# Two-layer hybrid decoder step on 8 cores: order of the norms, of the second mixer's drain, of the start and of the output store

**Profiler page.** How to read it: one execution, slowest core, us unless ns; L and a number is a source line. 1 busy time by engine, 2 the same in 40 slices (tenths; PEclk the granted TensorE clock), 3 DMA queues, 4 the chain that set the end, 5 groups by cost and what they waited for, 6 DMA issues and landing times.

```text
span 1108.8 us, 21851 instructions; the slowest of 8 cores (1104.2 to 1108.8 us)
## 1 busy us (share of the span) xinstructions
PE 1072.9 (97%) x8731; PEld 1004.7 (91%) x8731; DVE 544.9 (49%) x1314; ACT 449.6 (41%) x985; POOL 234.2 (21%) x304
## 2 busy tenths in 40 slices
PE   6899999999999999999999998999999999999995
PEld 6899999999999999999999697999999977999995
DVE  4636446446355364554553556667654446233302
ACT  5334344354353443443443434555543346232201
POOL 3413313223134043231331003111100032000001
PEclk9999999999999999999999989999999998899998
DMA  9617236435362352352315074665556433479871
GB/s 277 172 51 195 63 101 158 132 113 134 100 158 81 121 158 82 120 140 68 103 42 179 6 245 145 185 179 184 163 170 180 136 115 87 152 215 294 279 241 20
DMA packets 67120, 159.20 MB, mean 144 GB/s; under 512 B 31958, under 2 KB 34281, under 8 KB 66027
## 3 DMA queue, kind: packets, MB, share of 16 engines
q1 hardware_dynamic: 67019, 157.79, 47.8%
HBM read 153.70 MB, written 26.22 MB: 162 GB/s over the span
## 4 chain that ended last, share of the span: by engine, by line
PE 92%; DVE 2%; SPq 2%; DMA 1%; POOL 1%; issue 1%; ACT 0%; POOLq 0%; DVEq 0%; ACTq 0%
PE bank L127 20%; PE bank L128 19%; PE bank L129 19%; PE bank L449 14%; PE bank L925 5%; PE bank L956 3%; PE bank L969 2%; PE bank L934 1%; DMA w_raw<-weights 1%; SPq L596 1%; POOL arena L1242 1%; PE bank L1394 1%; PE bank L941 1%; PE bank L1383 1%; PE bank L1698 1%
## 5 line engine op out<-in xcount | busy, mean ns | idle before, releaser
L127 PE MATMUL bank<-hi_arena,w_hi 128*128 128x262 f32 (+5 forms) x1552 | 490.9, 316 | 16.8 <-DVE lo_arena L800 7.3
L128 PE MATMUL bank<-lo_arena,w_hi 128*128 128x262 f32 (+5 forms) x1552 | 477.9, 308 | 0.0
L129 PE MATMUL bank<-hi_arena,w_lo 128*128 128x262 f32 (+5 forms) x1552 | 477.4, 308 | 0.0
L127 PEld LDWEIGHTS bank<-hi_arena,w_hi 128*128 128x128 f32 x1552 | 294.5, 190 | 28.9 <-issue 8.9
L128 PEld LDWEIGHTS bank<-lo_arena,w_hi 128*128 128x128 f32 x1552 | 294.9, 190 | 0.4
L129 PEld LDWEIGHTS bank<-hi_arena,w_lo 128*128 128x128 f32 x1552 | 294.2, 190 | 0.0
L425 DVE TENSOR_TENSOR w_lo<-w_raw,w_hi 128x1024 fp32r<-128x1024 f32 (+1 forms) x98 | 118.6, 1210 | 183.3 <-ACT w_hi L417 183.2
L417 ACT CAST w_hi<-w_raw 128x1024 fp32r<-128x1024 f32 (+1 forms) x100 | 103.8, 1038 | 49.8 <-PE bank L129 33.7
L766 POOL TENSOR_TENSOR arena<-arena 128x264 f32<-128x264 f32 (+4 forms) x72 | 96.2, 1337 | 42.8 <-DVE arena L817 42.8
L759 POOL TENSOR_TENSOR arena<-arena 128x264 f32<-128x264 f32 (+4 forms) x72 | 62.2, 864 | 199.6 <-ACT arena L673 91.9
L449 PE MATMUL bank<-arena 128*128 128x132 f32 (+1 forms) x808 | 99.1, 281 | 2.5 <-ACT arena L1193 1.3
(11 more groups left out here) (177 smaller groups left out, 1141.9 us busy)
## 6 DMA issues: line engine op xcount, KB each, us to landing
w_raw<-weights SPq DMA_DIRECT2D x122, 512.0 KB, 4.9
arena<-weights SPq DMA_DIRECT2D x96, 512.0 KB, 4.7
roll<-cache SPq DMA_DIRECT2D x32, 511.8 KB, 6.0
roll<-cache SPq DMA_DIRECT2D x8, 511.0 KB, 6.3
arena<-weights SPq DMA_DIRECT2D x10, 384.0 KB, 4.7
w_raw<-weights SPq DMA_DIRECT2D x6, 384.0 KB, 4.0
arena<-x SPq DMA_DIRECT2D x4, 392.0 KB, 7.0
arena<-x SPq DMA_DIRECT2D x2, 768.0 KB, 17.7
```

The source lines that it names most:

```text
L127: pe.matmul(out, w_hi, x_hi, start=first, stop=False)
L128: pe.matmul(out, w_hi, x_lo, start=False, stop=False)
L129: return pe.matmul(out, w_lo, x_hi, start=False, stop=last)
```

**Old kernel.**

- time, median of 3 runs: 1108.74 us (1108.69 to 1109.54)
- the profiled execution: time: 1110.54 us
- its span on the slowest core (6): 1108.8 us
- spans of the eight cores: 1104.2 (core 2) to 1108.8 us
- TensorE busy, of the span: 97%
- DVE, ACT, POOL busy: 49%, 41%, 21%
- memory read and written: 162 GB/s over the span

**Reference program.**

```python
# layer 0: three branches of dilated window attention (128/1, 512/4, 2048/16), merged by denominators
# layer 1: sliding window attention (128), 16 query heads on 2 key heads, a learned sink per head
for i in range(2):
    hp = mixer(xp)                                   # prompt, 1024 tokens of 1024 features
    hs = mixer_sample(xs, caches)                    # 8 sample tokens at position 4096
    x = layer_norm(ALPHA * x + h, ln_g[i, 0], ln_b[i, 0])
    g, u = (x @ w_up[i])[:, :2816], (x @ w_up[i])[:, 2816:]
    g = conv_b + causal_depthwise_conv(g, width 3)   # the sample's last rows come from its state
    h = (silu(g) * u) @ w_down[i]
    x = layer_norm(ALPHA * x + h, ln_g[i, 1], ln_b[i, 1])
# layer_norm: (x - mean) * rsqrt(var + 1e-5) * gain + bias, over 1024 features
# out: x of prompt and sample, the new key/value windows and conv states
```

**Patch.**

- Start of mixer A: TensorE runs 12 products of constants once they are set, and 5 more once the first w_hi is there.
- Norm, all stages: DVE recentres pairs 0 and 1 ahead of the variance and pair 2 behind it, POOL pair 3 alone. The zeroing of the g banks' two columns moves from behind the mults to between variance and pair 2.
- Stage 0: DVE makes y of tiles 2, 3, 6 and 7, POOL of 0, 1, 4 and 5. TensorE's first g and u block (`first_two`) do all products with high halves of x first, then those with low halves.
- Stage 3: DVE makes tiles 5 and 7, POOL 1 and 3.
- Mixer B: AHEAD = 2, so q2 to q7 are projected in steps 0 to 11; scores have one pair of banks instead of two; the banks that come free take the start of output tiles 0 and 1 (`start_output`): pairs 0 to 5 of tile 0 in step 17, of tile 1 in step 18, then pair 6 of both. Trunk 1 adds pair 7. The sample's transpose and weighing move from steps 15 and 16 to 14 and 15, ACT's copies from 15 and 17 to 14 and 15.
- y is stored as (128 partitions, 8 tiles, 132 columns), so that a transfer of two tiles has 1056 B in one piece per partition, not 2 x 528 B; the host puts it in order.

```diff
@@ multiply_native: a list of tiles (part) in place of a half @@
@@ mixer_a, tensor @@
+        for ready, count, spins in ((m.s_set, 1, 12), (m.s_whi, 1, 5)):
+            pe.wait_ge(ready, count)
+            for _ in range(spins):
+                pe.matmul(pv_bank[:, 0:P], m.mean_w[:, :], m.mean_w[:, :], start=True, stop=True)
         every_slot(body)
@@ trunk, sync @@
-                    sp.wait_ge(*affine_done(m, LAST_STAGE, 2 * k + i))
-                sp.dma_start(dram["yT"].rearrange("(m p) t -> p m t", p=P)[:, 2 * k:2 * k + 2, :], two(z[1], k)).then_inc(m.s_stored, 16)
+                    if i and k > 1:
+                        sp.wait_ge(s_last, k - 1)
+                    else:
+                        sp.wait_ge(*affine_done(m, LAST_STAGE, 2 * k + i))
+                sp.dma_start(dram["y"][:, 2 * k:2 * k + 2], two(z[1], k)).then_inc(m.s_stored, 16)
@@ trunk, gpsimd, norm @@
-            for k in (2, 3):
-                pool.wait_ge(s_sq, 4 * stage + k + 1)
-                pool.tensor_tensor(two(zz, k), two(zz, k), spread(offset), ALU.subtract).then_inc(s_recentred_pool, 1)
+            pool.wait_ge(s_sq, 4 * stage + 4)
+            pool.tensor_tensor(two(zz, 3), two(zz, 3), spread(offset), ALU.subtract).then_inc(s_recentred_pool, 1)
             for i in range(KT):
+                if stage == 0 and i // 2 not in ON_POOL_Y:
+                    continue
                 if stage > 0:
-                    if i % 2 == 0:
+                    if i % 2 == 0 or stage == LAST_STAGE and i > 3:
                         continue
@@ trunk, vector, norm @@
+            def recentre(k):
+                dve.wait_ge(s_sq, 4 * stage + k + 1)
+                dve.tensor_tensor(two(zz, k), two(zz, k), spread(offset), ALU.subtract).then_inc(s_recentred_dve, 1)
+
             center(stage, (3,))
             dve.wait_ge(s_offset_there, stage + 1)
+            recentre(0)
+            recentre(1)
             dve.wait_ge(s_offset_sq, stage + 1)
             dve.wait_ge(s_var, stage + 1)
             need(dve, s_norm, 4 * stage)
             dve.tensor_tensor(rstd, var_bank[:, 0:n], offset_sq, ALU.subtract).then_inc(s_variance, 1)
-            for k in range(2):
-                dve.wait_ge(s_sq, 4 * stage + k + 1)
-                dve.tensor_tensor(two(zz, k), two(zz, k), spread(offset), ALU.subtract).then_inc(s_recentred_dve, 1)
+            if stage % 2 == 0:
+                for bank in g_bank:
+                    done = dve.memset(bank[:, 0:2], 0.0)
+                done.then_inc(s_pad, 1)
+            recentre(2)
             dve.wait_ge(s_sd, stage + 1)
             dve.reciprocal(rstd, rstd).then_inc(s_rstd, 1)
...
-            if stage % 2 == 0:
-                for bank in g_bank:
-                    done = dve.memset(bank[:, 0:2], 0.0)
-                done.then_inc(s_pad, 1)
+            if stage == LAST_STAGE:
+                for k in (2, 3):
+                    dve.wait_ge(s_norm, 4 * stage + k + 1)
+                    g, b = (m.ln[:, layer, 1, x, 2 * k + 1:2 * k + 2] for x in range(2))
+                    dve.tensor_scalar(zz[:, 2 * k + 1], zz[:, 2 * k + 1], g, b, ALU.mult, ALU.add).then_inc(s_last, 1)
+                return
             if stage > 0:
                 return
-            for k in range(4):
-                dve.wait_ge(s_y, 2 * k + 2)
+
+            def affine(i):
+                g, b = (m.ln[:, layer, 0, x, i:i + 1] for x in range(2))
+                dve.wait_ge(s_xhi, i + 1)
+                dve.tensor_scalar(zz[:, i], zz[:, i], g, b, ALU.mult, ALU.add).then_inc(s_ydve, 1)
+
+            def low(k):
+                if k in ON_POOL_Y:
+                    dve.wait_ge(s_y, 2 * ON_POOL_Y.index(k) + 2)
+                else:
+                    dve.wait_ge(s_ydve, k + 1)
                 dve.tensor_tensor(two(x1_lo, k), two(zz, k), f32(two(x1_hi, k)), ALU.subtract).then_inc(s_ln, 1)
+            # then: affine(2), affine(3), low(0), low(1), affine(6), affine(7), low(2), low(3)
@@ trunk, tensor @@
+        def first_two():
+
+            banks = [operand("g", 0, 0)[0][:, 0:n], operand("u", 0, 0)[0][:, 0:n]]
+            for out, b in zip(banks, (block("g", 0, 0), block("u", 0, 0))):
+                low_done(pe, m, b)
+                for kt in range(KT):
+                    pe.wait_ge(s_xhi, kt + 1)
+                    cols = slice(kt * P, (kt + 1) * P)
+                    pe.matmul(out, m.w_hi[:, b % RING, cols], x1_hi[:, kt], start=kt == 0, stop=False)
+                    pe.matmul(out, m.w_lo[:, b % RING, cols], x1_hi[:, kt], start=False, stop=False)
+            for out, b in zip(banks, (block("g", 0, 0), block("u", 0, 0))):
+                for kt in range(KT):
+                    pe.wait_ge(s_ln, kt // 2 + 1)
+                    done = pe.matmul(out, m.w_hi[:, b % RING, kt * P:(kt + 1) * P], x1_lo[:, kt], start=False, stop=kt == KT - 1)
+                done.then_inc(m.s_blk, 1)
...
                 if kind == "o" and i == 0:
-                    pe.wait_ge(m.s_b_done, 2)
+                    pe.wait_ge(m.s_b_done, 1)
+                part = [PAIRS - 1] if kind == "o" and i < 2 else None
@@ mixer_b @@
-    gemm, pv_bank, score, pt_bank = m.bank[6], m.bank[7], (m.bank[0:2], m.bank[2:4]), m.bank[4:6]
+    gemm, pv_bank, pt_bank = m.bank[6], m.bank[7], m.bank[2:4]
+    score = m.bank[0:2]
-    AHEAD = 3
+    AHEAD = 2
@@ mixer_b, scalar: the copies of steps 15 and 17 in 14 and 15, the second on a semaphore of its own @@
@@ mixer_b, tensor @@
         def scores(s):
-            need(pe, s_min, 2 * (s - 1))
+            need(pe, s_min, 2 * s)
...
+        def start_output(tile, kts):
+
+            b = T_AT[1] + tile
+            pe.wait_ge(m.w_in[raw_slot(b)], 16 * arrival(b))
+            pe.wait_ge(s_dsample, 1)
+            for kt in kts:
+                pe.wait_ge(s_ocp, kt + 1)
+                pe.matmul(m.bank[4 + tile][:, 0:N1], raw_view(m, b)[:, kt * P:(kt + 1) * P], m.b_o[:, kt],
+                          start=(kt == 0), stop=False)
+
-        for i in range(4):
+        for i in range(2):
             project(i)
         turn_values()
-        project(4)
+        for i in range(AHEAD):
+            project(2 + i)
 
         def body(s):
             if s < steps:
                 scores(s)
+            if s == 17:
+                start_output(0, range(PAIRS - 2))
             if 0 <= s - 2 < steps:
                 turn_probs(s - 2)
+            if s == 18:
+                start_output(1, range(PAIRS - 2))
             if 0 <= s - 3:
                 weigh_values(s - 3)
             if chunk_within(s):
                 project(2 + chunk_within(s), s % 2)
+            if s == 18:
+                for tile in range(2):
+                    start_output(tile, [PAIRS - 2])
...
-            if s == 15:
+            if s == 14:
                 pe.wait_ge(s_dnorm, 1)
                 pe.transpose(gemm[:, KEYS:KEYS + NH], m.b_dp[:, :], m.ident[0:NH, 0:NH]).then_inc(s_dtr, 1)
-            if s == 16:
+            if s == 15:
                 pe.wait_ge(s_dcp, 1)
                 pe.wait_ge(s_dvc, 1)
                 pe.matmul(gemm[:, 192:192 + NH], m.b_vd, m.b_dpt[:, :], start=True, stop=True).then_inc(s_dmul, 1)
```

More of the change, by code:

```diff
@@ L439, in multiply, with multiply_native @@
     return done
-def multiply_native(pe, m, b, out, x, first=True, last=True, ready=None, half=None):
+def multiply_native(pe, m, b, out, x, first=True, last=True, ready=None, part=None):
     pe.wait_ge(m.w_in[raw_slot(b)], 16 * arrival(b))
     w, nk = raw_view(m, b), pieces(b)
-    for kt in range(nk) if half is None else range(half * nk // 2, (half + 1) * nk // 2):
+    for kt in part or range(nk):
         if ready:
@@ L1057 @@
 FIRST_TILES = KT - 2
+ON_POOL_Y = (0, 2)
 def affine_done(m, stage, i):
-    return (m.trunk_sems["x_done"] if i % 2 else m.trunk_sems["x_high"]), KT + 4 * (stage - 1) + i // 2 + 1
+    if i % 2:
+        return m.trunk_sems["x_done"], 4 * stage + i // 2 + 1
+    return m.trunk_sems["x_high"], KT + 4 * (stage - 1) + i // 2 + 1
 def trunk(nc, m, layer):
@@ L1082, in trunk @@
         sem(x) for x in ("offset", "offset_there", "offset_squared", "variance", "recentred_dve", "recentred_pool"))
-    s_tables, s_keep, s_bias = (sem(x) for x in ("tables_in", "tail_out", "biased"))
+    s_tables, s_keep, s_bias, s_last, s_ydve = (sem(x) for x in ("tables_in", "tail_out", "biased", "last_tiles", "affine_dve"))
     m.s_tables_b, m.s_tail_out = s_tables, s_keep
@@ L1440, in operand @@
             return gates[i % 2][:, 2:] if kind == "g" else u_bank[i % 2], (x1_hi, x1_lo, z[0]), 0, ready
+        def first_two():
[12 more added lines that the diff above has]
+                done.then_inc(m.s_blk, 1)
         def body(kind, i, j):
             b = block(kind, i, j)
+            if layer == 0 and kind in "gu" and i == 0:
+                if kind == "g":
+                    first_two()
+                return
             out, (hi, lo, whole), k0, ready = operand(kind, i, j)
@@ L1447, in body @@
```

(20 more changed lines are left out.)

20 lines of the change are left out of this document (14 added, 6 removed).

**Outcome.** Faster: a run takes 0.66% less time than it did.

The changed kernel takes 1102.26 us in the median (1101.99 to 1102.49), the kernel before 1109.14 in the same comparison; the ratio is 0.9934, 95% interval 0.9909 to 0.9960. That is 6.9 us less, where 6.0 were forecast. The profiled execution took 1102.24 us with a span of 1100.4 on core 5; against the profiled execution of before, 1110.54, it is 8.3 less, since that one lay 1.4 above this median.

The account below looks back on a forecast made before the run. TensorE was taken to bound the kernel, with 92% of the chain. Terms -3.2 - 0.5 + 0.9 - 0.4 - 2.8 = -6.0 gave 1104.5 us profiled, 1102.7 median; range 1099.2 to 1106.9.

Parts of the forecast that it names:

- Start: Start of mixer A: the 17 added products gain 0, since the chain there waits for a transfer; bounds -0.1 to +0.1.
- First norm: First norm's end: sooner reciprocal, high-half products first and y shared by DVE and POOL give -3.2 us.
- rival 3: Recentring in the norms: POOL goes first and delays DVE, losing the reordering's 0.45 + 0.5; +1.6, 1104.3 us; chance 0.09.
- rival 5: First norm: low halves come late on DVE, TensorE stands behind its 32 products; +1.6, 1104.3 us; chance 0.07.
- Mixer B: Second mixer: projections, waits, moved output products and clock together cost +0.9 us; bounds -1.5 and +3.5; least certain term.
- (a) to (c): Mixer B: one projection leaves the preamble, -1.3; returns in two more steps, +2.1; scores wait for masks, 0 to +0.2.
- rival 4: Mixer B: single score bank sets the beat, filled steps cost 4.4 for 2.64; six give 1113.2 us; chance 0.06.
- (d): Mixer B, step 13: waiting for POOL's sample columns at full clock, a later clock fall gives back 0 to -1.0; taken -0.5.
- (e): Mixer B's drain: sample's transpose one step earlier makes TensorE wait 1.4 for probabilities; +0.9 to +1.4, taken +1.1.
- (g): Mixer B's output tiles: clock full gives -1.1, halved in all of them +1.7; taken as 0.
- (f): Mixer B's drain: 28 matmuls of output tiles 0 and 1 moved there fill idle pauses; -0.65.
- bytes of eight cores: Final store: bytes of cores ending together bind it, not pieces, so the store's term falls away; 1105.5 us; chance 0.15.

**Why the prediction was right, and where it wasn't.**

**Start.** Right as far as the runs can tell: no gain shows. The first products were quicker, and the transfers behind took it, as forecast. What the forecast did not have is that the longer wait for POOL's w_lo (2.98 for 2.24 before) let the granted clock fall to 0.50 on core 5, so the next chunk ran slower than before.

**First norm.** Right in the sum, -3.2 for -3.2. The reciprocal came 0.25 sooner (copy of the offset to reciprocal 3.92 to 3.67), not 0.45: DVE and POOL started within 0.04 and held each other up, 2.33 for DVE's two in place of 1.34, so the variance no longer began when TensorE's squares were there. This is the mechanism of rival 3, at a little over half of its 1.6: counted from the copy of the offset, the variance began 0.35, 0.28, 0.15 and 0.16 later than before in the four norms. What stands between variance and reciprocal got shorter (1.01 for 1.61), and that is the gain. From the reciprocal to g1 it is 11.6 in place of 14.6 (687.5 - 675.9; 691.2 - 676.6), -3.0 where the forecast had -2.75: the 48 products ran in 5.9 without a stop, and began 0.2 sooner behind the reciprocal than reckoned. The low halves were ready at 683.53 + 1.30 = 684.8, ahead of TensorE's turn for them, so rival 5 did not come. The -3.3 of the table is this -3.0 and the second norm's -0.3. The Trainium skill ("SBUF — State Buffer", "Who interferes with whom") has the shared ports as an exclusive lock; the trace agrees in that DVE's 1.34 and POOL's 1.2 end after 2.33 together, nearly one after the other.

**Second norm.** Sign right, at the edge of the bounds: the reciprocal came 0.3 sooner (3.95 to 3.66), not 0.5, by the same collision; the wait for POOL's tile stayed (0.70).

**Mixer B.** The sum was right, +0.8 for +0.9, but by two misses that cancel. (a) to (c) came as forecast: the first step 1.3 sooner, TensorE's wait for V's bias there (0.57), step 12 0.9 later, filled steps of 2.65, so that rival 4 did not come. (d) gave 1.0 and not 0.5: TensorE reached the sample's scores at full clock, waited 0.74 for POOL's columns, and began them 50.9 behind the second reciprocal, as before (51.0). From these scores to the third reciprocal, (e) to (g), it is 32.2 in place of 31.25, +0.9 where the forecast had +0.45. The wait for the probabilities was 1.69, not 1.4, and the clock fell in it; and (f), -0.65 for the moved output products, is not borne out: the first tile's ran at half clock, and the run without them is no longer. How much of the 0.9 is (e), (f) or (g) the runs don't tell. The step was also not as broad as it should have been: the forecast took one core's drain as the kernel's, while its length varies by 4 us with the clock, and the change took away the short cases (rows of core 7 in the earlier trace rows had shown a late fall).

**Third norm.** -0.2 for -0.4: the reciprocal was not sooner at all (2.22 after the offset's copy, 2.20 before); g0 was, released by its tile.

**Last norm and store.** The step that missed: the store's term was -2.8 with bounds -0.5 and -3.8; from the fourth reciprocal on, the profile gained 5.0, and the kernel with the store alone about 3.5 in the time. Mechanism right (pieces), size wrong: I took core 2's 3.0 as the floor, but those were 528 B pieces too, only with less company. The rival, bytes of eight cores, falls: eight cores whose spans lie within 2.3 us landed the same bytes in 1.9. The Trainium skill ("DMA: Bandwidth & Descriptors", the table at its head) takes 512 B as enough for line rate; here 528 B pieces took 2.1 to 6.6 and 1056 B pieces 1.8 to 1.9, so the measurement decides against that rule for this store.

**The sum.** On the profiled execution, for which it was made, 1104.5 was forecast and 1102.24 measured, 2.3 off, and 2.2 of that is the store. On the medians it is 0.4 off, 1102.7 and 1102.26, as the kernel before lies lower against its profiled execution there. So the nearness of the median is in part luck, and in mixer B too the sum is better than its terms. The lower end of the range, by its own parts, would be 1099.8 - 1.0 = 1098.8, not 1099.2; nothing hangs on it.

**What to carry to other kernels.**

A store that everything waits for is worth trying in the fewest pieces that the layout allows, and the floor of its landing is to be looked for at that piece size, not at the quickest core with the old one. Products that are moved into a thin stretch may run at its clock: here the first twelve took 3.01, where twelve took 2.0 before (an estimate from 32 in 5.31). An instruction that is moved out of one collision can land in the next, as POOL's did. Where cores of one execution differ by more than the change is worth, read a stretch on all of them before its term is set.

**What the runs showed that I had not expected.**

The landing of 1056 B pieces did not depend on company: 1.7 to 2.1 in all runs, with eight cores that end within 2.3 us or with one alone. That of 528 B pieces did, from 2.1 to 6.6. The same program's mixer B took 78.1 on one core and 82.3 on another of the same execution, with the granted clock as the one difference that the windows show. And 20 products of constants held the clock up for the whole drain and cost as much as that gave, or more.
